# Hybrid mLSTM, stick-breaking and memory-attention layer: first key turn later, VectorE tasks and output panels in another order

### Which function is being tuned?

```python
def mlstm_chunkwise(q, k, v, i_pre, f_pre):       # q, k, v: (B, S, H, d), chunks of 128
...
    def step(carry, inp):
        C, n, m = carry
...
        num = (jnp.einsum("bhts,bhse->bhte", s, vb)
               + inter_w[..., None] * jnp.einsum("bhtd,bhde->bhte", qb, C))
        den = jnp.sum(s, axis=-1) + inter_w * jnp.einsum("bhtd,bhd->bht", qb, n)
        h = num / jnp.maximum(jnp.abs(den), jnp.exp(-m_t))[..., None]
...
def reference(x, mem, g_pre, w_in, conv_w, conv_b, i_bias, f_bias, g_mlstm_head, g_sb_head,
              g_mem_head, g_mem, w_mem_kv, w_out, g_post):
...
        h = rmsnorm(x, g_pre)
        u = h @ w_in
        (q_m, k_m, v_m, o_m, z_m, i_m, f_m,
         q_s, k_s, v_s, z_s, q_c, z_c) = jnp.split(u, split_idx, axis=-1)
        qk = causal_dwconv(jnp.concatenate([q_m, k_m], axis=-1).astype(f32),
                           conv_w.astype(f32), conv_b.astype(f32))
        q_m2, k_m2 = jnp.split(jax.nn.silu(qk), 2, axis=-1)
        h_m = mlstm_chunkwise(...)                                     # 4 heads x 128
        h_m = jax.nn.sigmoid(o_m.astype(f32)) * head_rmsnorm(h_m, g_mlstm_head).reshape(B, S, D_MLSTM)
        y_m = h_m * jax.nn.silu(z_m.astype(f32))
        h_s = stick_breaking_attention(...)                            # 4 heads x 64
        y_s = head_rmsnorm(h_s, g_sb_head).reshape(B, S, D_SB) * jax.nn.silu(z_s.astype(f32))
        kv = rmsnorm(mem, g_mem) @ w_mem_kv
...
        h_c = memory_cross_attention(...)                              # 4 heads x 64, 256 memory tokens
        y_c = head_rmsnorm(h_c, g_mem_head).reshape(B, S, D_MEMX) * jax.nn.silu(z_c.astype(f32))
        y = jnp.concatenate([y_m, y_s, y_c], axis=-1).astype(dt) @ w_out
        x = x + rmsnorm(y, g_post)
```

### What was edited?

- On TensorE the first two thirds of half tile (1, second half) are issued ahead of the first key turn; the turn of the attention sums is issued between two parts of the last value tile; value tiles 4 and 5 are cut so that parts of them stand between the turns of the shares; four small matmuls are added in the first projection.
- On VectorE the normalisation of the attention sums is issued ahead of the low part of z_c, the low part of o_m0 behind the last convolution of the first half, the low part of v_m0 ahead of two key tasks, and the turned shares in another order among the query convolutions.
- The copies of the numerators and of the state go from VectorE to ScalarE. The output panel that shares a slot with weights (out3) is used last and not second; its low part is issued before the numerators are finished and not after, and its transfer waits for the first half of the o_m product alone.
- The second x piece comes in two halves, and the last key weights in two pieces.

```diff
@@ -74,8 +74,8 @@
             "k_m1": "k_m31", "o_m0": "o_m", "o_m1": "o_m"}
-KEY_PIECES = [(0, 0, HALF), (0, HALF, S)] + [(k, 0, S) for k in range(1, KT)]
-KEY_WEIGHTS = [(0, 1), (1, 2), (2, 4), (4, 8)]
+KEY_PIECES = [(k, t, t + HALF) for k in range(2) for t in (0, HALF)] + [(k, 0, S) for k in range(2, KT)]
+KEY_WEIGHTS = [(0, 1), (1, 2), (2, 4), (4, 6), (6, 8)]
 NATURAL = [(0, 2), (2, 4), (4, 6), (6, 8), (NT, NT + 2)]
 NATURAL_IN = (0, 1, 0, 1, 1)
 NATURAL_NO = (1, 1, 2, 2, 3)
...
@@ -105,7 +106,7 @@
 IN_PANELS = [name for name in PANEL_COL if name != "k_s"]
-OUT_COLS = [(0, HALF), (3 * PW, PW), (2 * PW, PW)]
+OUT_COLS = [(0, HALF), (2 * PW, PW), (3 * PW, PW)]
 def hybrid_block(nc, x, x_t, gate_in, mem, mem_t, params, w_in, w_keys, w_gate, w_mem, w_out, g_head,
...
@@ -588,15 +592,21 @@
                 return pe.matmul(bank(BANK[f"k_s{half}{a}"]), wp[i][:, slot, k, P * a:P * a + P], htp[j][:, k, tok],
                                  start=(k == 0 and i == 0 and j == 0), stop=(k == KT - 1 and i == 1))
+            def pieces_to(k, half):
+                return 2 * k + half + 1 if k < 2 else k + 3
+
             for k in range(KT):
+                if k == 1:
+                    for _ in range(KEEP_UP):
+                        pe.matmul(bank(7, P), ident[:, :], ident[:, :], start=True, stop=True)
                 pe.wait_ge(wk_hi, k + 1)
                 for half in range(2):
-                    pe.wait_ge(hi_done, k + 2 if k else half + 1)
+                    pe.wait_ge(hi_done, pieces_to(k, half))
                     for a in range(2):
                         key_pass(k, half, a, 0, 0)
                 if k < KT - 1:
                     for half in range(2):
-                        pe.wait_ge(lo_done, k + 2 if k else half + 1)
+                        pe.wait_ge(lo_done, pieces_to(k, half))
                         for a in range(2):
                             key_pass(k, half, a, 0, 1)
                     pe.wait_ge(wk_lo, k + 1)
...
@@ -772,17 +782,20 @@
             sb_turn(0, 1)
             own_queries(0)
             own_queries(1)
+            values(4, 0, KT)
             sb_turn(1, 0)
             sb_scores(2)
+            values(4, KT, LOW)
             sb_turn(1, 1)
-            values(4)
+            values(4, LOW)
             sb_values(0)
             sb_turn(2, 0)
             sb_scores(3)
+            values(5, 0, KT)
             sb_turn(2, 1)
             own_queries(2)
             own_queries(3)
-            values(5, 0, LOW)
+            values(5, KT, LOW)
             sb_turn(3, 0)
             values(5, LOW)
             sb_turn(3, 1)
@@ -790,10 +803,11 @@
             open_group("z_s")
             columns_of("z_s", "z_s", 0, OWN).then_inc(pj_done, 1)
             sb_values(1)
-            values(OWN)
+            values(OWN, 0, LOW)
+            turn_sums()
+            values(OWN, LOW)
             half_tile(0, 0)
-            turn_sums()
             half_tile(1, 0)
             open_group("z_c")
             columns_of("z_c", "z_c", 0, OWN).then_inc(pj_done, 1)
@@ -817,13 +831,14 @@
                 last.then_inc(kv_done, 1)
             half_tile(0, 1)
+            half_tile(1, 1, 0, LOW)
             pe.wait_ge(cv_out, 2 * H)
             pe.wait_ge(b_ready, H)
             pe.wait_ge(t_copied, 2 * H)
             pe.wait_ge(v_ready, NT)
             pe.wait_ge(ones_set, 1)
             turn_keys(0)
-            half_tile(1, 1)
+            half_tile(1, 1, LOW)
             add_state(0)
             turn_keys(1)
@@ -839,7 +854,7 @@
             turn_keys(3)
             open_group("o_m")
-            columns_of("o_m", "o_m1", 1, OWN)
+            columns_of("o_m", "o_m1", 1, OWN).then_inc(o_first, 1)
             add_state(3)
             columns_of("o_m", "o_m0", 0, OWN).then_inc(pj_done, 1)
...
@@ -893,7 +908,7 @@
                 open_group(f"out{n}")
                 if n == 1:
                     pe.wait_ge(ns_first, 1)
-                if n == 1:
+                if n == 2:
                     wait_low("out3")
                 else:
                     pe.wait_ge(out_lo, 3 if n else 2)
...
@@ -1048,9 +1064,9 @@
             func(sq[:, 0:PW], bank(b, PW, PW), ACT.Copy, scale=rsx[:, OWN:OWN + 1]).then_inc(qt_ready, 1)
             act.wait_ge(qt_ready, 1)
             act.sem_inc(bank_free[BANK["q_sc"]], 1)
+            high("v_m0")
             act.wait_ge(cols_log, 1)
             func(cols[:, 0:NT + 1, :], cols[:, 0:NT + 1, :], ACT.Exp).then_inc(cols_ready, 1)
-            high("v_m0")
             act.wait_ge(qt_done, 1)
             func(q_hi[:, :, :].rearrange("p m t -> p (m t)"), bank(5), ACT.Copy).then_inc(q_ready, 1)
@@ -1115,10 +1131,10 @@
                      ).then_inc(zsc_sig, 1)
             gate_sigmoid(0, "z_s")
-            high("k_m0")
             act.wait_ge(av_done, 2)
             act.wait_ge(mem_sums_ready, 1)
             func(os_t[:, 0:2, :].rearrange("p m t -> p (m t)"), bank(7, 2 * P), ACT.Copy).then_inc(ost_ready, 1)
+            high("k_m0")
             copy_values(OWN)
             high("z_c")
             conv_first("k", 0, 0)
@@ -1166,7 +1182,18 @@
             act.wait_ge(o_ready, 1)
             act.sem_inc(bank_free[BANK["o_m"]], 1)
             high_out(2)
+
+            def two(t):
+                return t.rearrange("p (b h) e -> p b (h e)", b=2)
+
+            def two_banks(b):
+                return ps[:, b * HALF:(b + 2) * HALF].rearrange("p (b n) -> p b n", b=2)[:, :, 0:2 * VW]
+
+            act.wait_ge(n_done, 1)
+            func(two(ns[:, :, :]), two_banks(1), ACT.Copy).then_inc(ns_first, 1)
             high("out3")
+            act.wait_ge(kv_done, OWN)
+            func(two(cst[:, :, :]), two_banks(5), ACT.Copy).then_inc(cst_ready, 1)
             act.wait_ge(pj_done, G["z_m"] + 1)
             func(sq[:, :], bank(BANK["z_m"]), ACT.Sigmoid, scale=own_rs).then_inc(z_sig, 1)
...
@@ -1418,9 +1446,9 @@
             dve.tensor_tensor(qs_lo[:, :, :].rearrange("p m t -> p (m t)"), bank(5),
                               q_hi[:, :, :].rearrange("p m t -> p (m t)").bitcast(F32), ALU.subtract).then_inc(q_low, 1)
+            low("v_m0")
             for h in range(1, H - 1):
                 low_part_of_keys(h)
-            low("v_m0")
             for half in vm:
                 dve.memset(half[:, :, :, DH:VW], 1.0)
             dve.memset(halo[:, :, :], 0.0).then_inc(ones_set, 1)
@@ -1439,17 +1467,17 @@
             sb_scan(1)
             sb_share(1)
             conv_scale("q", 0)
+            sb_turned(1, 0)
             conv_scale("q", 1)
-            sb_turned(1, 0)
             sb_turned(1, 1)
+            sb_scan(2)
+            sb_share(2)
             conv_taps("q", 0)
             conv_taps("q", 1)
-            sb_scan(2)
-            sb_share(2)
             conv_gate("q", 0)
             conv_gate("q", 1)
+            sb_turned(2, 0)
             low("q_m1")
-            sb_turned(2, 0)
             sb_turned(2, 1)
             sb_scan(3)
             sb_share(3)
@@ -1474,36 +1502,35 @@
             gate_product(0, "z_s")
             low("k_m0")
-            low("z_c")
-            conv_scale("k", 0, 0)
-
             dve.wait_ge(p_ready, 1)
             chain(dve.reciprocal(r8[:, H:2 * H], sums[:, :]))
-            conv_taps("k", 0, 0)
-            low("k_m1")
             dve.wait_ge(os_turned, 1)
             dve.tensor_copy(os_[:, :, :].rearrange("p h e -> p (h e)"), bank(7)).then_inc(os_ready, 1)
-            conv_scale("k", 1, 0)
-            conv_gate("k", 0, 0)
-            conv_taps("k", 1, 0)
-            low("o_m1")
-            gate_product(1, "z_c")
             dve.wait_ge(os_ready, 1)
             chain(dve.tensor_tensor(sq[:, :].rearrange("p (h e) -> p h e", h=2 * H), os_[:, :, :], os_[:, :, :],
                                     ALU.mult))
             chain(dve.tensor_reduce(ss8[:, :], sq[:, :].rearrange("p (h e) -> p h e", h=2 * H), AX_X, ALU.add))
             chain(dve.tensor_tensor(ss8[:, :], ss8[:, :], r8[:, :], ALU.mult))
             dve.tensor_tensor(u8[:, :], ss8[:, :], r8[:, :], ALU.mult).then_inc(sc_ms, 1)
+            low("z_c")
+            conv_scale("k", 0, 0)
+            conv_taps("k", 0, 0)
+            low("k_m1")
+            conv_scale("k", 1, 0)
+            conv_gate("k", 0, 0)
+            conv_taps("k", 1, 0)
+            low("o_m1")
+            gate_product(1, "z_c")
             conv_scale("k", 2, 0)
             conv_gate("k", 1, 0)
             conv_taps("k", 2, 0)
             dve.wait_ge(s_grow, 16)
             chain(dve.tensor_tensor(gates[:, HALF:D], gates[:, HALF:D], g_row[:, HALF:D], ALU.mult))
-            low("o_m0")
             conv_scale("k", 3, 0)
             conv_gate("k", 2, 0)
             conv_taps("k", 3, 0)
             conv_gate("k", 3, 0)
+            low("o_m0")
             def weighted_keys(t):
                 dve.wait_ge(kt_done, t + 1)
...
@@ -1553,17 +1576,15 @@
```

(46 more changed lines are left out.)

### Where does the old version spend its time?

How to read it: one execution, slowest core, us unless ns; L and a number is a source line. 1 busy time by engine, 2 the same in 40 slices (tenths; PEclk the granted TensorE clock), 3 DMA queues, 4 the chain that set the end, 5 groups by cost and what they waited for, 6 DMA issues and landing times.

```text
span 256.2 us, 3560 instructions; the slowest of 8 cores (248.3 to 256.2 us)
## 1 busy us (share of the span) xinstructions
PE 236.2 (92%) x1443; PEld 208.8 (81%) x1443; DVE 172.1 (67%) x267; ACT 119.0 (46%) x164; POOL 2.9 (1%) x19
## 2 busy tenths in 40 slices
PE   7799999999899799979899999999579999999691
PEld 7488899999789787868788978988368889999491
DVE  1459632999996815689885035899969758479723
ACT  3457562585685197335314143455185432723112
POOL 4000000000000000000000000000000000000000
PEclk9999999999999999999999999999978888888887
DMA  5999659997346310021040299340812206733002
GB/s 138 326 299 338 220 181 295 313 331 249 114 164 203 86 43 0 0 97 69 0 164 3 84 274 258 124 164 0 277 53 66 97 0 190 223 110 138 0 0 82
DMA packets 11983, 36.99 MB, mean 144 GB/s; under 512 B 1216, under 2 KB 6336, under 8 KB 9664
## 3 DMA queue, kind: packets, MB, share of 16 engines
q1 hardware_dynamic: 11536, 36.48, 44.6%
q10 hardware_dynamic: 432, 0.29, 0.5%
HBM read 35.20 MB, written 0.52 MB: 139 GB/s over the span
## 4 chain that ended last, share of the span: by engine, by line
PE 55%; DVE 28%; DMA 7%; ACT 6%; issue 2%; DVEq 0%; ACTq 0%
PE ps L528 33%; PE ps L588 7%; DVE wlo L1229 6%; DMA braw<-in_w_in 4%; DVE k_m L1383 3%; DMA wraw<-in_w_keys 3%; PE ps L882 3%; PE ps L814 3%; DVE blo L1229 2%; DVE keep L1398 2%; PE ps L807 1%; ACT k_m L911 1%; DVE mt L1275 1%; PE ps L732 1%; DVE ks_low L1335 1%
## 5 line engine op out<-in xcount | busy, mean ns | idle before, releaser
L528 PE MATMUL ps<-whi,ht 128*128 128x256 f32 (+1 forms) x240 | 45.4, 342 | 0.0
L911 ACT ACTIVATE whi<-wraw 128x2048 fp32r<-128x2048 f32 (+1 forms) x23 | 31.9, 1388 | 22.8 <-DMA wraw<-in_w_in 12.2
L1229 DVE TENSOR_TENSOR wlo<-wraw,whi 128x2048 fp32r<-128x2048 f32 x15 | 34.3, 2285 | 10.6 <-ACT whi L911 10.2
L528 PEld LDWEIGHTS ps<-whi,ht 128*128 128x128 f32 x240 | 37.3, 196 | 4.8 <-issue 0.5
L528 PE MATMUL ps<-ht,whi 128*128 128x512 f32 x128 | 33.6, 420 | 0.4 <-ACT whi L911 0.4
L528 PEld LDWEIGHTS ps<-ht,whi 128*128 128x128 f32 x128 | 25.7, 205 | 6.0 <-issue 0.8
L528 PE MATMUL ps<-wlo,ht 128*128 128x256 f32 (+1 forms) x120 | 23.8, 342 | 1.4 <-DVE wlo L1229 1.4
L528 PEld LDWEIGHTS ps<-wlo,ht 128*128 128x128 f32 x120 | 18.9, 196 | 3.8 <-DVE wlo L1229 1.6
L1383 DVE SCALAR_TENSOR_TENSOR k_m<-k_in,pt,k_m 128x512 f32<-128x512 f32 x24 | 18.0, 750 | 2.6 <-ACT k_m L911 2.0
L588 PE MATMUL ps<-ht,whi 128*128 128x512 f32 x64 | 17.0, 396 | 1.6 <-ACT whi L911 1.0
L528 PE MATMUL ps<-vhi,ht 128*128 128x264 f32 x128 | 17.0, 285 | 0.0
(11 more groups left out here) (259 smaller groups left out, 395.6 us busy)
## 6 DMA issues: line engine op xcount, KB each, us to landing
wraw<-in_w_in SPq DMA_DIRECT2D x12, 1024.0 KB, 6.4
nat<-in_x SPq DMA_DIRECT2D x4, 1024.0 KB, 9.2
x_raw<-in_x_t SPq DMA_DIRECT2D x7, 512.0 KB, 13.2
x_raw<-in_w_out SPq DMA_DIRECT2D x3, 1024.0 KB, 9.5
wraw<-in_w_mem_kv SPq DMA_DIRECT2D x2, 1024.0 KB, 12.9
braw<-in_w_in SPq DMA_DIRECT2D x2, 1024.0 KB, 7.0
vraw<-in_w_in SPq DMA_DIRECT2D x1, 1024.0 KB, 17.1
m_raw<-in_mem_t SPq DMA_DIRECT2D x1, 1024.0 KB, 13.1
```

The source lines that it names most:

```text
L528: last = pe.matmul(dst, stat(i, k), move(j, k), start=(n == 0), stop=(n == 3 * KT - 1))
L911: return act.activation(dst, src, f, **kwargs)
L1229: dve.tensor_tensor(lo, raw, hi.bitcast(F32), ALU.subtract).then_inc(w_lo, 1)
```

### What were the times without the change?

| | |
|---|---|
| median of 3 runs | 258.19 us (257.58 to 258.5) |
| profiled execution, its own time | 257.96 us |
| its span, slowest core (core 7) | 256.2 us |
| spans of the 8 cores | 248.3 us (core 3) to 256.2 us |
| mean granted TensorE clock, core 7 and core 3 | 0.948 and 0.982 |
| TensorE matmul busy | 236.2 us, 92% of the span |
| VectorE busy | 172.1 us, 67% |
| ScalarE busy | 119.0 us, 46% |
| chain that ended last | TensorE 55%, VectorE 28%, DMA 7%, ScalarE 6% |

### What was predicted before the run?

TensorE was taken to bound the kernel nearly everywhere, with waits for VectorE. Terms of 4.5, 1.7, 1.4 and about 1.3 us gave 249.3 us; 2 us for the clock, less a small loss, gave 247.5 us, range 242.5 to 252.5 us.

### Faster or slower?

The edit saved 3.6% of the run time.

The changed kernel took 248.46 us (median of 4 runs, 247.0 to 249.39) against 257.88 us (256.69 to 258.5) for the kernel before in the same comparison: the ratio is 0.9642, 95% interval 0.9598 to 0.9686, so 9.4 us or 3.6% faster. The profiled execution took 249.01 us. Medians are of all executions, ratios and their intervals of the fast ones alone, and the profiled executions of the kernel before and of the changed kernel without its key part were slow ones.

The account below looks back on a forecast made before the run.

Parts of the forecast that it names:

- main cause: First key turn: TensorE's largest wait for VectorE, 4.5 us, should vanish with two thirds of a half tile ahead.
- VectorE having slack behind: Behind the first key turn: VectorE gains only about 2.5 us but is busy just 7.10 of 10 us on core 7.
- The clock: Behind the first key turn: TensorE may speed up if the idle stretch caused the clock's fall; 2 us counted.
- the 6 us that might come: Behind the long wait: possible further gain if the idle stretch lowered the clock, until VectorE limits TensorE.
- The end: Among the output matmuls: the wait for the low part of out3 goes, 1.7 us off.
- The 1.4 us of the low part of v_m0: TensorE's wait for VectorE's low part of v_m0 goes, 1.4 us off.
- The 1.3 us counted for the shares and the start: Short waits between the turns of the shares, the longest 0.8 us, and the start: about 1.3 us off.
- The strongest way to a slower time: From the value tiles on: TensorE without pauses is granted 0.81 much earlier, 261 us; slower given 0.04.

Follow-up runs that it names:

- the changed kernel without its key part: Changed kernel with the half tile behind the first key turn again and VectorE's first key half in its old order: 254.51 us against 255.99 us.
- the whole key part: Kernel before with two thirds of half tile ahead of first key turn, attention sums turned and normalised earlier, low part of o_m0 later: 249.59 us, ratio 0.9677.

### Why was the prediction right, and which of its terms were off?

The prediction said 247.5 us, in a range of 242.5 to 252.5 us; the changed kernel took 248.46 us where the kernel before took 257.88 us. Direction, size and main cause came out; several of the terms that the time was added up from did not, and that the sum came within 1 us owes something to luck.

**The main cause** is the first turn of the mLSTM keys. In the kernel before TensorE stood idle ahead of it for 3.1 to 5.7 us on the eight cores, waiting for a chain of VectorE tasks, and its granted clock fell to 0.50 in that idle stretch or within about 1 us behind it. The change issues two thirds of a half tile, 16 matmuls, ahead of the turn and takes two tasks out of VectorE's chain. The kernel before with this part of the change alone took 249.59 us against 257.0 us, and the whole change 247.21 us on the same chip: three quarters of the gain. The changed kernel with the half tile behind the turn again and VectorE's tasks in their old order took 254.51 us where the kernel before took 255.99 us on the same chip, and a wait of 3.6 to 5.5 us was back.

**Its parts.** The prediction took the whole wait as gain (4.5 us; the mean of the cores is 4.3 us) and counted on VectorE having slack behind, which it read on core 7 (busy 7.10 of 10 us). That core's clock stood at 0.81; in the changed kernel it is at 1.00 there and VectorE is busy 8.72 of 10 us. At full clock the stretch from the first addition to the state to the product with the state takes 33.2 us in the kernel before and 33.3 to 34.2 us in the changed one, a small loss. Alone, the half tile ahead gave 1.1% (253.38 us against 255.99 us), because every core then waited 1.5 to 1.8 us for the weighted keys. VectorE had to be relieved too: with the attention sums normalised where it had stood idle (2.7 us on core 7) and the low part of o_m0 put behind the last convolution, the gain was 3.2% on another chip, the interval of 2.5 to 4.0% clear of the 0.7 to 1.5% of the half tile alone, and in the changed kernel 0.2 to 0.6 us of the new waits are left on seven cores and 1.3 us on the slowest. Between the first stick-breaking scores and the first addition to the state, the kernel before takes 95.5 us, the half tile ahead alone 91.8 us and the whole key part 89.1 us (sum of two phases, mean of eight cores).

**The clock** was predicted as open, with 2 us counted. It was settled by filling the idle stretch with 14 matmuls that do no useful work: on seven cores the key turn and the half tile behind it then took 6.0 us instead of 7.6 to 8.5 us, at a granted clock of 1.00, where the kernel before is at 0.50 until 3.5 to 5.4 us into them. The eighth still waited 2.7 us and its clock fell; a core that still waited 2.6 us kept 1.00. So the fall comes from the idle stretch, and it costs 1.6 to 2.5 us a core. That kernel as a whole was only 1.0 us faster (0.1 to 1.9): the slowest core in its profile was the one that still fell, and the next, 0.6 us shorter, had lost its time much earlier. The 2 us counted meet this size by luck, as they were meant as a part of something else: the 6 us that might come were read from core 7, which stayed at 0.81 for the rest of the span, together with core 6. That is another thing than the fall to 0.50: on core 6 the clock was back at 1.00 for about 5 us before it went to 0.81, as the windows of the kernel before show (us, busy of PE, PEld, DVE, ACT, POOL, clock, DMA):

```profile
186.00:188.00 2.00, 1.59 (x6) 1.50 (x7) 0.80 (x3) 1.94 (x4) 0.00 (x0) 0.50 0.03 8
...
190.00:192.00 2.00, 2.00 (x10) 1.60 (x9) 1.68 (x3) 2.00 (x2) 0.00 (x0) 1.00 0.00 0
192.00:194.00 2.00, 2.00 (x10) 1.68 (x9) 1.96 (x3) 1.10 (x2) 0.00 (x0) 1.00 0.00 0
194.00:196.00 2.00, 2.00 (x18) 1.96 (x18) 2.00 (x4) 0.07 (x1) 0.00 (x0) 0.90 0.30 57
196.00:198.00 2.00, 2.00 (x10) 1.69 (x9) 1.97 (x4) 2.00 (x2) 0.00 (x0) 0.81 0.97 410
```

What sets it off was not tested, and no gain is put down to it.

The Trainium skill, page "TensorE: Matmul & The Clock Gate", section "What's actually happening", says that the array runs at half its full clock when it has been idle and that activity releases it. By that rule the fill had to keep the clock up, and the traces agree on seven of eight cores: 0.50 behind the idle stretch, 1.00 with the stretch filled.

**The end was sized at 1.7 us; it gave about 1.3 us.** The output panel out3 is used last in the changed kernel, and its low part is made ahead of the numerators. The step that failed: the wait for this low part was taken as struck out, with nothing behind it. The 1.7 us were read on a core at 0.81; at full clock this wait is 2.3 us. It is gone, but TensorE now arrives earlier at the turn of the mLSTM gates and waits 2.2 us there, where with the old end seven cores wait 0.5 to 1.0 us. The chain through the numerators, the norm and the gates on VectorE sets this point. Moving the low part ahead of it also pushed its start back. In the changed kernel, core 3, the 8 matmuls of the product with the state start at 224.19 us and take 1.05 us, and VectorE gets to the result at 226.15 us, behind the low part of out3:

```profile
223.94 2.28 DVE L1256 TENSOR_TENSOR wlo<-wraw,whi 128x2048 fp32r<-128x2048 f32 x1
226.15 1.12 DVE L1590 SCALAR_TENSOR_TENSOR ns<-ps,cols,ns 128x129 f32<-128x129 f32 x4
```

From the product with the state to the end the changed kernel takes 22.4 and 22.1 us in two executions, and 23.3 us with the old end. On cores whose clock stays at 1.00 up to the last matmul it is 21.4 or 21.5 us against 22.8 to 23.0 us.

**The 1.4 us of the low part of v_m0 came out nearly whole.** VectorE makes it ahead of two other tasks now, and TensorE's wait for it is gone on all cores. From the start of the stick-breaking values to the first scores TensorE needs 65.6 to 66.9 us in the four profiled executions of kernels that have this task moved, 66.4 us on average, and 67.2 to 68.2 us in the four of kernels that don't, 67.7 us on average. No run moved this task alone. In the first execution of the changed kernel a part of it was lost again: TensorE was busy without a break there, as in the kernel before, but its clock was lower for a while, core 0:

```profile
55.00:60.00 5.00, 5.00 (x41) 5.00 (x40) 4.63 (x9) 3.38 (x3) 0.00 (x0) 0.89 0.94 309
60.00:65.00 5.00, 5.00 (x40) 4.96 (x38) 4.49 (x15) 3.42 (x7) 0.00 (x0) 0.81 0.52 177
65.00:70.00 5.00, 5.00 (x35) 4.87 (x35) 4.78 (x9) 2.08 (x6) 0.00 (x0) 0.81 0.35 147
```

All eight cores show 0.92 to 0.97 from 60 to 90 us in that execution. In the second one six of them show 1.00, so the low clock doesn't come with the change every time; what brings it was not tested.

**The 1.3 us counted for the shares and the start are not there.** The turned shares are made in another order among the query convolutions, parts of two value tiles stand between their turns, and the first x pieces and key weights come in finer pieces. The three waits between the turns of the shares sum to 2.0 us before and 2.4 us after, and TensorE reaches the stick-breaking values at 31.4 us both before and after, for all the finer first pieces. The phases give the term the wrong sign: from the first scores to the first key turn TensorE needs 86.5 us with the key part alone, and 87.2, 87.2 and 87.4 us in three profiled executions that have the shares and the value tiles in their new order too, some 0.7 us more. No run reordered these alone.

The strongest way to a slower time, a low clock from the value tiles on, 261 us, did not come: from 90 to 180 us the clock is 1.00 on every core, before and after. A short form of it did, in one of two executions: each core stood at 0.81 for 13 to 16 us between 47 and 73 us.

### What carries over to other kernels?

An idle stretch of TensorE costs its length and can then cost some work behind it at half clock, here 4.3 us and 1.9 us on average; fill it with work that is already free to run, and price both. Such a fill only pays in full if the engine that it waited for is relieved too: here the half tile alone gave 1.1%, and with VectorE's optional tasks moved off the chain into its idle stretch 3.2%. A wait at the end that is struck out uncovers the next one on the same chain: look for when the last input of the following step is ready (here the gates) before counting the wait as gain.
